# Branch projections of a two-layer diffusion step in three passes of high and low parts, x kept in memory during the branches, and the last expert's rows added by a one-hot product

### What does this kernel compute?

```python
def trunk_layer(x, cvec, lp, lam_init, ctx_kv):
    ...
    h = rms_norm(x, lp['rms1_g']) * (1 + sc1) + sh1
    u = h @ lp['w_in']
    ...
    o = rms_norm(o, lp['subln_g']) * (1.0 - lam_init)
    y_a = o.reshape(B, L, A_WIDTH) @ lp['w_proj_a']
    y_b = multiscale_pool(up, lp['pool_w'], lp['pool_scale']) @ lp['w_proj_b']
    y_c = conformer_conv(uc, lp['conv_w'], lp['conv_b'], lp['conv_ln_g'], lp['conv_ln_b']) @ lp['w_proj_c']
    ga, gb, gc = jnp.split(jax.nn.sigmoid(h @ lp['w_gate'] + lp['b_gate']), N_BRANCH, axis=-1)
    x = x + g1 * ((ga * y_a + gb * y_b + gc * y_c) @ lp['w_out'])

    h2 = rms_norm(x, lp['rms2_g']) * (1 + sc2) + sh2
    x = x + g2 * expert_choice_ffn(h2, lp['w_router'], lp['w1'], lp['w3'], lp['w2'])
    return x, own_kv

def expert_choice_ffn(h, w_router, w1, w3, w2):
    ...
    ye = jnp.einsum('becf,efd->becd', hid, w2) * gate[..., None].astype(h.dtype)
    def combine(ib, yb):
        return jnp.zeros((L, D), yb.dtype).at[ib.reshape(-1)].add(yb.reshape(-1, D))
    return jax.vmap(combine)(idx, ye)
```

### What does the change do?

The branch projections use `three`, so their weights and their inputs are split into high and low parts: ScalarE copies (`pw_hi0`, `pw_hi1`, `brp_hi`, `brc_hi`, `ot_hi`), VectorE subtracts (`pw_lo`, `brp_lo`, `brc_lo`, `ot_lo`). To make room, x is stored to memory after the first norm and loaded again during merge chunk 8, and the merged tensor takes its place. The turning of the attention heads, formerly all within merge chunk 0, is spread over chunks 0 to 3, and the convolution taps over chunks 1 to 5 instead of 0 to 4. In the expert stage the rows of experts 0 to 14 are loaded back while the last expert is computed; five of their eight column tiles are added to x between its products, and its own rows are added by a product with a one-hot matrix `place`, built by comparing token numbers with the token of each slot.

```diff
...
 CONV_FIRST = 10
+LAST_BANKS = (0, 2, 6)
+NTURN = 5
 GS_FIRST = 2
-CONV_MERGE = (6, 16, 16, 16, 20)
+CONV_MERGE = (0, 13, 13, 14, 17, 17)
+TURNS = ((0, 0), (0, 2), (1, 0), (2, 0), (3, 0))
 
...
-        ot = sb("ot", [P, HEADS, TOK], r_m)
+        ot_hi = sb("ot_hi", [P, TT, HEADS, P], r_m, F32R)
...
-        acc = sb("moe_tok", [P, TT, D], r_ring + 73728)
+        places = sb("token_numbers", [SLOTS, TOK], r_m)
+        place = sb("slot_of_token", [SLOTS, TOK], r_ring, F32R)
+        yh = sb("ye_hi", [SLOTS, D], r_ring + 4096, F32R)
+        yl = sb("ye_lo", [SLOTS, D], r_ring + 8192, F32R)
...
-        mg = sb("merged", [P, KT, TOK], r_ring + 73728)
+        mg = sb("merged", [P, KT, TOK], r_x)
+        ot_lo = sb("ot_lo", [P, TT, HEADS, P], r_ring + 77824, F32R)
+        pw_hi1 = sb("proj_hi_upper", [P, 4, CW], r_ring + 73728, F32R)
+        pw_lo = sb("proj_lo", [P, KT, CW], r_raw + 8192, F32R)
...
+        brp_lo = sb("pool_branch_lo", [P, GROUPS, TOK], r_t2 + 13728, F32R)
+        brp_hi = sb("pool_branch_hi", [P, GROUPS, TOK], r_t2 + 23968, F32R)
+        conv_sq = sb("conv_squares", [P, GROUPS, TOK], r_t2 + 23968)
+        conv_sums = sb("conv_row_sums", [P, TOK], r_t2 + 13728)
+        brc = sb("conv_branch", [P, GROUPS, TOK], r_t2 + 13728)
+        brc_lo = sb("conv_branch_lo", [P, GROUPS, TOK], r_t2 + 13728, F32R)
+        brc_hi = sb("conv_branch_hi", [P, GROUPS, TOK], r_t2 + 23968, F32R)
         sigd = sb("sigd", [P, 2, TOK], r_t2 + 34208)
...
+        acc = [sb(f"moe_tok{t}", [P, D], at) for t, at in enumerate((r_raw + 8192, r_t2 + 32768, r_t2 + 36864, r_raw + 12288, r_v + 1280))]
+        pw_hi0 = sb("proj_hi", [P, 4, CW], r_v, F32R)
...
+        x_kept = nc.dram_tensor("x_kept", [P, KT, TOK], F32, kind="Internal").ap()
...
+                        if l and (n, u) == (0, 1):
+                            sp.wait_ge(s["acc_ps"], (NTURN + KT) * l)
...
+                    if i == 8:
+                        sp.dma_start(mm_[:], x_kept).then_inc(s["x_back"], 16)
...
+                pool.dma_start(x_kept, x[:]).then_inc(s["x_kept"], 16)
...
-                    if e < EXPERTS - 1:
-                        gather(e + 1)
+                    if e == EXPERTS - 1:
+                        pool.dma_start(places[:], places_in.partition_broadcast(SLOTS)).then_inc(s["places_in"], 16)
+                        break
+                    gather(e + 1)
                     pool.wait_ge(s["ye_r"], seen("ye_r"))
                     nc.gpsimd.indirect_dma_start(moe_rows, bass.IndirectOffsetOnAxis(ap=index[:, e:e + 1], axis=0), ye[:], None,
                                                  compute_op=ALU.add).then_inc(s["scat"], 16)
                     pool.wait_ge(s["scat"], seen("scat", 16))
                 for t in range(TT):
-                    pool.dma_start(acc[:, t], moe_rows[t * P:(t + 1) * P, :]).then_inc(s["acc_in"], 16)
...
-                    skip_raw(1)
+                    act.wait_ge(s["raw_full1"], seen("raw_full1", 32))
+                    ins = nc.scalar.copy(pw_hi0[:], raw[:, 1, 0:4])
+                    if b == 0:
+                        ins = nc.scalar.copy(pw_hi1[:], raw[:, 1, 4:8])
+                    ins.then_inc(s["pw_high"], 1)
                     if i == 0:
+                        for j in range(GROUPS):
...
-                    if i == 0:
-                        for t in range(TT):
+                    for n, (at, _) in enumerate(TURNS):
+                        if at == i:
                             act.wait_ge(s["o_ps"], seen("o_ps"))
-                            nc.scalar.mul(ot[:, :, t * P:(t + 1) * P], flat[:, 6 * 512:8 * 512].rearrange("p (h n) -> p h n", n=P),
-                                          st[:, 5:6]).then_inc(s["o_turned"], 1)
+                            nc.scalar.mul(ot_hi[:, TT - 1 - n], flat[:, 6 * 512:8 * 512].rearrange("p (h n) -> p h n", n=P),
+                                          st[:, 5:6]).then_inc(s["ot_high"], 1)
...
+                            ins.then_inc(s["act"], 1)
+                            act.wait_ge(s["act"], seen("act"))
+                            nc.scalar.copy(brc_hi[:, j], brc[:, j]).then_inc(s["bc_high"], 1)
...
+                    if e == EXPERTS - 1:
+                        for c in range(2):
+                            act.wait_ge(s["mdone"], seen("mdone", 0) + e * NCH + 11 + c)
+                            nc.scalar.activation(yh[:, c * EW:(c + 1) * EW], ps[0:SLOTS, 4 + c, :], ACT.Copy, scale=gates[:, e:e + 1]).then_inc(s["ye_high"], 1)
+                        return
...
-                    for t in range(TT):
+                    for t in range(TT - 1, -1, -1):
...
+                    n = CONV_MERGE[i] if i < len(CONV_MERGE) else 0
+                    conv(min(n, 4))
                     split_low((i + 1) % 2, 0)
+                    dve.wait_ge(s["pw_high"], seen("pw_high"))
+                    ins = nc.vector.tensor_tensor(pw_lo[:, 0:4], raw[:, 1, 0:4], pw_hi0[:].bitcast(F32), ALU.subtract)
+                    if b == 0:
+                        ins = nc.vector.tensor_tensor(pw_lo[:, 4:8], raw[:, 1, 4:8], pw_hi1[:].bitcast(F32), ALU.subtract)
+                    ins.then_inc(s["pw_split"], 1)
                     if i == 0:
                         heads_scaled()
-                    if i < len(CONV_MERGE):
-                        conv(CONV_MERGE[i])
+                        for j in range(GROUPS):
+                            dve.wait_ge(s["bp_high"], seen("bp_high"))
+                            nc.vector.tensor_tensor(brp_lo[:, j], brp[:, j], brp_hi[:, j].bitcast(F32), ALU.subtract).then_inc(s["bp_split"], 1)
+                        dve.wait_ge(s["x_kept"], seen("x_kept", 16))
+                    if i == 8:
+                        for j in range(GROUPS):
+                            dve.wait_ge(s["bc_high"], seen("bc_high"))
+                            nc.vector.tensor_tensor(brc_lo[:, j], brc[:, j], brc_hi[:, j].bitcast(F32), ALU.subtract).then_inc(s["branch_c"], 1)
...
+                    for n, (at, _) in enumerate(TURNS):
+                        if at == i:
+                            dve.wait_ge(s["ot_high"], seen("ot_high"))
+                            nc.vector.scalar_tensor_tensor(ot_lo[:, TT - 1 - n], flat[:, 6 * 512:8 * 512].rearrange("p (h n) -> p h n", n=P), st[:, 5:6],
+                                                           ot_hi[:, TT - 1 - n].bitcast(F32), ALU.mult, ALU.subtract).then_inc(s["o_turned"], 1)
                     dve.wait_ge(s["proj"], seen("proj", 2))
+                    dve.sem_inc(s["raw_free1"], 1)
...
+                        dve.wait_ge(s["x_back"], seen("x_back", 16))
...
+                        if (e, n) == (EXPERTS - 1, 10):
+                            dve.wait_ge(s["places_in"], seen("places_in", 16))
+                            nc.vector.tensor_scalar(place[:], places[:], st[0:SLOTS, 62:63], None, ALU.is_equal).then_inc(s["place_ready"], 1)
...
+                def ye_low(c):
+
+                    dve.wait_ge(s["ye_high"], seen("ye_high"))
+                    nc.vector.scalar_tensor_tensor(yl[:, c * EW:(c + 1) * EW], ps[0:SLOTS, 4 + c, :], gates[:, EXPERTS - 1:EXPERTS],
+                                                   yh[:, c * EW:(c + 1) * EW].bitcast(F32), ALU.mult, ALU.subtract).then_inc(s["ye_low"], 1)
+
+                for j in range(NTURN + KT):
+                    k = j if j < NTURN else j - NTURN
+                    if j == NTURN:
+                        ye_low(0)
+                    if j == NTURN + 2:
+                        ye_low(1)
+                    if NTURN <= j < 2 * NTURN:
+                        dve.wait_ge(s["x_new"], seen("x_new", 0) + k + 1)
                     dve.wait_ge(s["acc_ps"], seen("acc_ps"))
-                    b = 2 * (k % 3)
+                    b = LAST_BANKS[j % 3]
                     nc.vector.scalar_tensor_tensor(x[:, k, 0:LAT], ps[:, b, :], mods_of[l][:, 40 + k, 1:2], x[:, k, 0:LAT], ALU.mult, ALU.add)
                     nc.vector.scalar_tensor_tensor(x[:, k, LAT:TOK], ps[:, b + 1, 0:CTX], mods_of[l][:, 40 + k, 0:1], x[:, k, LAT:TOK],
                                                    ALU.mult, ALU.add).then_inc(s["x_new"], 1)
+                seen("x_new", NTURN + KT)
+                if l < DEPTH - 1:
...
-                def branch_part(j, c, src, kt):
+                def branch_part(j, c, b):
 
                     a, e = MCUTS[c]
                     out = ps[:, 3 + j, 0:e - a] if c == 0 else ps[:, 5, 256 * j:256 * j + e - a]
+                    kt = KT if b == 0 else GROUPS
                     for k in range(kt):
-                        ins = pe.matmul(out, raw[:, 1, k, j * P:(j + 1) * P], src[:, k, a:e], start=(k == 0), stop=(k == kt - 1))
+                        wh = (pw_hi0 if k < 4 else pw_hi1)[:, k % 4, j * P:(j + 1) * P]
+                        if b == 0:
+                            ins = three(out.rearrange("p (t n) -> p t n", n=P), wh, pw_lo[:, k, j * P:(j + 1) * P],
```

(112 more changed lines are left out.)

19 lines of the change are left out of this document (7 added, 12 removed).

### Where does the old version spend its time?

The page is one execution under the profiler, slowest core; times in us unless marked ns, Lnnn a source line. Parts: engine busy times, 40 slices in busy tenths (PEclk is TensorE's granted clock), DMA queues, the critical chain, the costliest instruction groups (busy, mean ns, idle before and its releaser), DMA issues.

```text
span 3054.6 us, 40745 instructions
## 1 busy us (share of the span) xinstructions
PE 2809.3 (92%) x16674; PEld 2202.1 (72%) x16674; DVE 1882.3 (62%) x1929; ACT 1501.3 (49%) x1941; POOL 360.1 (12%) x233
## 2 busy tenths in 40 slices
PE   6999997999997999999879999989999599999996
PEld 5988876888875666666579777778889456666664
DVE  2166566652337888888633666658323578888884
ACT  4245454202127777777542455441122467777773
POOL 0411010000011101111113111100000211111110
PEclk8999999999998999999989999999999799999998
DMA  7132321221268999999822233122213399999995
GB/s 238 58 100 77 91 90 64 63 83 49 70 222 299 371 372 376 374 375 375 291 80 70 77 104 104 59 70 70 64 61 118 145 307 375 375 372 374 372 376 188
DMA packets 373482, 595.31 MB, mean 195 GB/s; under 512 B 12976, under 2 KB 164656, under 8 KB 373040
## 3 DMA queue, kind: packets, MB, share of 16 engines
q1 hardware_dynamic: 360208, 546.42, 51.0%
q0 software_dynamic: 13088, 46.28, 5.2%
HBM read 566.97 MB, written 25.69 MB: 194 GB/s over the span
## 4 chain that ended last, share of the span: by engine, by line
PE 70%; DMA 13%; DVE 7%; ACT 5%; issue 3%; SPq 1%; POOL 0%; DVEq 0%; POOLq 0%; ACTq 0%
PE ps L1270 17%; PE ps L1272 17%; PE ps L1271 17%; DMA m_raw<-in_w 9%; PE ps L1536 9%; DVE m_lo L1207 2%; PE ps L1461 2%; PE ps L1494 2%; DMA raw<-in_w_ada 1%; PE ps L1314 1%; ACT probs L520 1%; DVE stats L1020 1%; PE ps L1483 1%; DMA xg<-h_rows,token_of_slot 1%; SPq L314 1%
## 5 line engine op out<-in xcount | busy, mean ns | idle before, releaser
L798 ACT CAST m_hi<-m_raw 128x2048 fp32r<-128x2048 f32 x384 | 733.1, 1912 | 283.0 <-DMA m_raw<-in_w 264.4
L1207 DVE TENSOR_TENSOR m_lo<-m_raw,m_hi 128x2048 fp32r<-128x2048 f32 x384 | 861.5, 2284 | 14.3 <-PE ps L1272 13.2
L1270 PE MATMUL ps<-h_hi,w_hi 128*128 128x384 f32 (+2 forms) x1408 | 442.6, 314 | 17.1 <-DVE h_lo L943 9.4
L1272 PE MATMUL ps<-h_hi,w_lo 128*128 128x384 f32 (+2 forms) x1408 | 436.6, 310 | 0.0
L1271 PE MATMUL ps<-h_lo,w_hi 128*128 128x384 f32 (+2 forms) x1408 | 436.4, 310 | 0.0
L1270 PE MATMUL ps<-m_hi,xs_hi 128*80 128x512 f32 x1024 | 406.9, 397 | 3.4 <-DVE xs_lo L1224 3.4
L1271 PE MATMUL ps<-m_lo,xs_hi 128*80 128x512 f32 x1024 | 404.3, 395 | 0.0
L1272 PE MATMUL ps<-m_hi,xs_lo 128*80 128x512 f32 x1024 | 404.2, 395 | 0.0
L870 DVE TENSOR_TENSOR w_lo<-raw,w_hi 128x2048 fp32r<-128x2048 f32 x68 | 157.9, 2321 | 300.6 <-ACT w_hi L563 290.4
L563 ACT CAST w_hi<-raw 128x2048 fp32r<-128x2048 f32 x46 | 87.6, 1906 | 486.7 <-DMA raw<-in_w_gate 314.7
L1270 PE MATMUL ps<-w_hi,h_hi 128*128 128x256 f32 x960 | 284.4, 296 | 3.1 <-ACT pool_branch L647 1.8
(11 more groups left out here) (252 smaller groups left out, 4191.9 us busy)
## 6 DMA issues: line engine op xcount, KB each, us to landing
m_raw<-in_w SPq DMA_DIRECT2D x384, 1024.0 KB, 10.3
raw<-in_w_in SPq DMA_DIRECT2D x72, 512.0 KB, 6.1
raw<-in_w_ada SPq DMA_DIRECT2D x64, 512.0 KB, 4.7
raw<-in_w_gate SPq DMA_DIRECT2D x48, 512.0 KB, 6.7
ada_in_a<-in_w_ada SPq DMA_DIRECT2D x10, 1024.0 KB, 11.9
raw<-in_w_proj_a SPq DMA_DIRECT2D x16, 512.0 KB, 4.6
raw<-in_w_out SPq DMA_DIRECT2D x16, 512.0 KB, 6.0
moe_rows<-zeros POOLq DMA_DIRECT2D x10, 512.0 KB, 7.5
```

The costliest lines, as they stand in the source:

```text
L798: nc.scalar.copy(m_hi[:, g % HIS], m_raw[:, g % RAWS]).then_inc(s["m_high"], 1)
L1207: nc.vector.tensor_tensor(m_lo[:, g % LOS], m_raw[:, g % RAWS], m_hi[:, g % HIS].bitcast(F32), ALU.subtract).then_inc(s["msplit"], 1)
L1270: pe.matmul(out, wh, xh, start=first, stop=False, skip_group_check=True)
L1272: return pe.matmul(out, wl, xh, start=False, stop=last, skip_group_check=True)
```

### How long did it take before?

| | before |
|---|---|
| median of 3 runs | 3060.66 us |
| profiled execution, its own time | 3056.43 us |
| its span | 3054.6 us |
| mean granted TensorE clock | 0.965 |
| TensorE matmul busy | 2809.3 us (92%) |
| VectorE busy | 1882.3 us (62%) |
| ScalarE busy | 1501.3 us (49%) |
| GpSimd busy | 360.1 us (12%) |
| chain that ended last: TensorE, DMA, VectorE, ScalarE | 70%, 13%, 7%, 5% |
| bytes moved by DMA | 595.31 MB |

### What was predicted before the run?

TensorE was taken to bound the merge: 50 us saved on branch products, 36 after the charge of 7 us per layer, plus 15 us at the last expert, made 51 us and 3010 us, range 2990 to 3034 us.

### Did it help?

The edit hardly moved the run time (-0.26%).

| | before | after |
|---|---|---|
| median of 20 runs | 3057.49 us | 3050.18 us |
| lowest to highest | 3047.78 to 3064.06 us | 3038.4 to 3061.54 us |
| ratio after to before, 95% interval | | 0.9974 [0.9964, 0.9984] |
| span of the profiled execution | 3054.6 us | 3052.2 us |

What follows compares the result with a forecast made beforehand.

Steps and rivals of the forecast that it cites:

- Product times: Merge, TensorE: three-pass branch products take 7.05 and 14.09 us instead of 8.62 and 17.23, 25 us less per layer.
- The loss in chunk 0: Merge chunk 0: weight and branch splits ahead of the branch delay its start to near 542 us; 7 us per layer charged.
- In the other chunks about 18 us of VectorE work fit into 21: Merge chunks other than chunk 0: VectorE's work of about 18 us fits into 21 us.
- The rival: Merge: splits make VectorE late for every branch product, 120 us of waiting, about 3115 us; chance 0.04 for slower by over 0.3%.
- The last expert: End of each layer: scatter and reload leave the path, transposes and tiles are added; about 7 us saved per layer, 15 in all.
- The forecast's own terms: Last expert's product to last x update, 26.1 and 30.3 us; added: transposes 5.6, tiles about 10, reload delay perhaps 4 us.

### Why was the prediction wrong?

A merge has 12 chunks, counted from 0, each a gate product and then a branch product. The main cause: the three-pass branches were to save 18 us in each layer's merge and instead made the merges 7.8 and 10.2 us longer (316.9 to 324.7 and 327.1 us), because ScalarE and VectorE split the gate weights of the next chunk before the branch weights of the present one. The branch product so waited for weights that it does not use. With that order turned, and nothing else changed, the merges took 300.8 and 300.3 us and the kernel 2996.7 us instead of 3050.2. Of the 54 us that the two merges were longer than forecast, 51 came back.

Point by point:

- *Product times* (a branch product of four input tiles from 8.62 to 7.05 us, one of eight from 17.23 to 14.09): right. The trace of the change has 7.06 and 14.11 us.
- *The loss in chunk 0*, charged with 7 us per layer, later chunks included: for chunk 0 right in mechanism, and right in size with some luck. Chunk 0 went from 27.1 to 32.1 us, 5.0 us longer where the product alone would have made it 1.6 us shorter. The branch was to start near 542 us; it started at 544.4, in a merge that began 1.9 us later. But the wait was 4.8 us and not the 7.7 us from the end of the gate product (534.3) to 542; the gate product itself took 16.8 us instead of 14.2, at a granted clock of 0.83, which no term foresaw, and the three head turnings that moved to later chunks gave back 2.4 us.
- *"In the other chunks about 18 us of VectorE work fit into 21"* (the us of a chunk), so that no branch product would wait there: this step failed. The work does fit, and with the order turned VectorE did the same 172 us in a merge of 301 us without holding up a branch product after chunk 0. But a sum of work says nothing of when each piece can start. ScalarE and VectorE take their instructions one after another, and ahead of the branch splits stood gate splits whose weights had not landed. In layer one TensorE waited 10.0 us for this in chunk 8, 4.4 in chunk 4 and 3.4 in chunks 5, 6, 9 and 11.
- *The x traffic* had no term in the sum. Its load stood in one queue between the weights of chunk 8 and the gate weights of chunk 9, which ScalarE could take up at 762.8 us. With the load moved behind them, and nothing else changed, they landed 5.6 us after their issue instead of 12.4, the wait of chunk 8 fell from 10.0 to 2.6 us and the kernel took 3036.1 us. With the order of the splits turned instead, the late landing remained and cost no wait.
- *The clock* had no term either. Behind the waits of 4.8, 4.4 and 10.0 us the products ran at the lower clock of 1.2 GHz for some microseconds: with N = 384 columns they started 0.32 us apart instead of 0.17. The product behind the longest wait took 9.5 us instead of 7.1. In the merge of layer one TensorE was busy 302.1 us in the change and 293.8 us with the order turned, for the same products: 8.3 us of 24 are clock, the rest are waits. Some 2.3 of the 8.3 us stood in the first gate product (16.8 against 14.5 us), ahead of all these waits.
- *The rival*, a branch product late by 5 us in each of 24 chunks, named the right engine but not its reason, which is program order; the waits of the branch products came to 23 and 26 us per layer, not 60.
- *The last expert*, forecast as 15 us: low by 12 in the expert stages. They became 13.2 and 13.9 us shorter, 27 in all; over the five kernels with this part the sum is 21 to 27 us. The forecast's own terms (26.1 and 30.3 us less 5.6, 10 and 4 each) give 17 us, not 15. What follows the last product takes about 11 us, as forecast (10). The terms ahead of it were too large: 5.6 us of transposes and 4 us of delay by the reload were charged, and the stretch from the gathered rows to that product grew by 6.0 us in layer one and 1.2 us in layer two. With this part alone (branches as before, x kept on chip) the kernel took 3040.9 us, 16 us less than before. That this is close to 15 is luck: its expert stages gained 22.7 us, and the way to the merge of layer two and the merge of layer one lost 8.0 and 2.6 us.

In the chunks that no wait touches, the forecast's arithmetic is exact. With the order turned, chunks 1 to 11 of layer one took 268.7 us against 289.9 before, 21.2 us less. Seven products at 1.57 us and four at 3.14 us give 23.6 us, less three turnings of heads at 0.8 us that moved there from chunk 0.

Two statements of the Trainium skill bear on this. In the Trainium skill, the page "Perfetto Trace Analysis", section "Tensor Engine Instruction (MATMUL, LD_WEIGHTS)", says that "ACT/DVE/GPSIMD are strict FIFO". The trace agrees: the high part of the convolution branch was ready at 755.5 us and VectorE, idle for 13.9 us, took its low part only at 768.3 us, behind the gate weights. In the Trainium skill, the page "TensorE: Matmul & The Clock Gate", section "Wait — 56ns, not 53.3ns?", has matmuls of N columns start N / 1.2 GHz apart when cold and N / 2.4 GHz plus some 2.5 ns when warm. For N = 384 that makes, as an estimate from the page, 320 and 162.5 ns. The trace has 0.32 us in the cold stretch, which agrees, and 0.174 us in the warm one, 7% more; the measurement decides.

One difference stays open. From the updated x to the merge of layer two the kernel before needs 473.9 us. The five others need 477.8 to 481.9 us, also the one that has only the part for the last expert (481.9). So the stores of x are not its cause. All but some 1 us of it lies in the attention stage, and there it is TensorE's clock: the same matmuls take longer at a lower granted clock. That stage of layer two in the kernel before, then in the kernel with only the part for the last expert (start and end in us, length, then busy time and instructions of TensorE, its weight loads, VectorE, ScalarE, GpSimd, granted clock, DMA share, GB/s):

```profile
1651.86:2018.63 366.77, 328.86 (x2640) 284.51 (x2641) 233.33 (x376) 179.57 (x471) 38.71 (x26) 0.97 0.28 87
```

```profile
1636.65:2010.19 373.54, 336.08 (x2640) 289.53 (x2641) 233.04 (x376) 179.60 (x471) 38.72 (x26) 0.95 0.27 85
```

The five kernels with the change or a part of it have TensorE busy for 333.5 to 336.8 us here, at 0.94 to 0.95. In layer one the same stage varies nearly as much, from 370.1 to 376.1 us over the six kernels at 0.94 to 0.96, and the kernel before stands in the middle with 372.4. So the 473.9 us may be one favourable execution: of the kernel before there is one trace, and nothing shows that the change lowers this clock.

### What carries over to other kernels?

When work is added to engines that feed the bottleneck, compare start times and not only sums: for each operand ask which instructions stand ahead of it in its engine's program, and which load each of those waits for. Put what is needed soonest first, in the engines' programs and in the load queue; here the order alone was worth 53 us, seven times the whole change. The waits of 4.4 to 10.0 us on TensorE each left a stretch at half clock behind them in this kernel, where the wait of 2.6 us left none, so a wait of the longer kind is to be priced above its length.

### What did the runs show of the hardware that was not expected?

A plain f32 product is slower than three passes of high and low parts, as the forecast had worked out from two lengths in the trace; what surprises is its price per column. 32 matmuls with 10240 columns in all took 17.04 to 17.23 us (the trace lists each of them as two, hence x64), 96 matmuls with 30720 columns took 14.09 us, both at the granted clock of 1.00. Per column that is 1.67 us per thousand against 0.46, a factor of 3.6; the saving of 18% is what three passes leave of it.

Keeping TensorE at work through the end of a layer also keeps its clock. From the last expert's product on, first the kernel before:

```profile
1514.00:1543.00 29.00, 7.39 (x46) 5.95 (x48) 10.42 (x15) 8.46 (x9) 4.20 (x6) 0.65 0.55 175
```

then the kernel after:

```profile
1529.00:1539.00 10.00, 9.24 (x62) 8.19 (x61) 7.41 (x16) 7.07 (x9) 0.00 (x0) 1.00 0.01 2
```

The granted clock is 0.65 before and 1.00 after, so the transposes of the token rows run at full clock too. At the end of layer two it is 0.61 before (3018 to 3044 us) and 1.00 after (3030 to 3042 us), and the chain of waits there has 25 transposes in 5.58 us before the change and 10 in 1.17 us after it, 0.22 against 0.12 us each.
